# Conv stage of a two-group trunk: more depthwise taps and row products beside each gated chunk, the diagonal taps released earlier, one modulation group moved to the next stage

## The chip, the cores and the metric

The kernel runs on one NeuronCore of a Trainium2 chip. The metric is the device time of one execution in microseconds (us). Engines: TensorE (PE), VectorE (DVE), ScalarE (ACT), GpSimd (POOL), and the sync engine (SP), whose queue issues all DMAs.

## What is computed

A trunk of two layers, each with three sub-blocks, on 128 context tokens and 256 sample tokens of width 1024. Layer 0 has the Conformer convolution module as its middle block (stage 1 of six), layer 1 a DeltaNet mixer (stage 4); the others (0, 2, 3, 5) are SwiGLU blocks.

```
m = silu(cond) @ w_mod[l] + b_mod[l]              # 9 groups of 1024 columns a layer, 18 in all
x = LN(alpha*x + gate * block(x*(1 + scale) + shift))

def conv_module(h, ...):
    a = h @ w1 + b1
    a = a[..., :D_MODEL] * jax.nn.sigmoid(a[..., D_MODEL:])
    a = (dwconv_grid(a, dw) if on_grid else dwconv_seq(a, dw)) + dwb
    a = jax.nn.silu(layer_norm(a, lng, lnb))
    return a @ w2 + b2
```

The depthwise convolution has 31 taps. The context tokens are convolved along the sequence; of the sample grid (4 rows of 64), the first 512 channels along the rows, the other 512 down the columns.

## The kernel before

Channels lie on the partitions: eight *chunks* of 128 channels (KC = 8), 384 tokens in the free dimension. There is no scheduler; every engine runs a list written out by hand, with waits on semaphores.

**Products.** A weight *unit* is 1024 x 128. SP loads it into one of four slots of `w_raw` (`load_unit`, L355), ACT rounds it to `w_hi` (`upper_w`, L611), DVE makes the rest `w_lo` (`lower_w`, L830, called *lowering* here), and PE does three matmuls for each of 8 slices (L1236 to L1238). A slot is loaded again when its unit has been rounded and lowered.

**Modulation groups.** The 18 groups of `m` are spread over the program. SP loads eight slices of a group (`load_mod`, L361, four slots; each waits until PE has used the slice four before it), PE multiplies them (`mod_slice`, L1280, four matmuls each, L1284), DVE copies the sums out (`copy_mod`, L834, L837), PE turns them (`turn_mod`, L1288, L1293), and DVE adds the bias (`store_mod`, L839, L845). `MOD_BESIDE_IN` says how many groups lie beside the in-products of a SwiGLU stage, one to a round of two pairs of units; `MOD_BESIDE_GLU` and `MOD_BESIDE_TAPS` those of the Conv stage. All loads stand in one queue, in the order in which they were written.

**Conv stage.** *Gated chunks*: for each chunk PE computes two units (value and gate), ACT the sigmoid (L778), DVE the product of both (`glu`, L896, L900, L903). Four groups are spread over these chunks. The taps fall into three kinds. Those of the context tokens and columns are on DVE (`tap_step`, L921, adds at L913 and L916, one list `V_TAPS` for the seven chunks other than 3): `V_BESIDE_GLU` of them stand behind each gate, the rest behind the last. Those along the rows of chunks 0 to 2 are products on ACT (`row_product`, L762, L774), which POOL adds up (L518); a product may run four ahead of its add. `ROW_BESIDE_GLU` stand behind each sigmoid. Chunk 3 (`PE_CHUNK`) is convolved by PE with diagonal matrices that ACT makes (L789, PE L1567 and L1568). Among the taps of DVE and ACT stand the lowerings and roundings: at each chunk two units for two chunks later; beside chunks 6 and 7 these are the first four units of the out-projection, which SP loads behind the first four slices of the next group. Then follow the means over the channels (L1583), the variance, the norm and the out-projection.

PE's list between the last gated chunk and the means:

```
pe.wait_ge(glu_ready, KC + 1)
turn_mod(mod_in_chunk[1], MOD_BESIDE_GLU - 1)
for k in range(KC):
    mod_slice(mod_taps_chunk, 0, k)
for tap in range(TAPS):
    if tap % 16 == 1:
        turn_mod(mod_taps_chunk, tap // 16)
    if tap % 2:
        mod_slice(mod_taps_chunk, 1 + tap // 16, tap % 16 // 2)
    pe.wait_ge(diag_ready, tap + 1)
```

Of the kernel before, what the change touches and what calls it, by code (L numbers as in the profile page):

```python
# [13 lines left out]
KC = D // P  # L14
# [28 lines left out]


MOD_FIRST = 2
MOD_BESIDE_IN = {0: 3, 2: 4}
MOD_BESIDE_OUT = {3: 2}
MOD_BESIDE_GLU = 4
MOD_BESIDE_TAPS = 3
MOD_COLS = 32  # L50
MW = D // 4

# [1 line left out]
def program(nc, x_prompt, x_sample, state_delta, c, c_ctx, w_mod, b_mod, ln_g, ln_b, ffn_w_in, ffn_w_out,  # L54
# [5 lines left out]
    with ctx:  # L60
# [223 lines left out]
        sigm_ready = sem("sigm_ready")  # L284
# [26 lines left out]

        PE_CHUNK = KC // 2 - 1
        V_TAPS = [(o, tap) for o in range(KC) if o != PE_CHUNK for tap in range(TAPS)]
        V_BESIDE_GLU = 18
        ROW_TAPS = [(o, tap) for o in range(PE_CHUNK) for tap in range(TAPS)]
        ROW_BESIDE_GLU = 8

        def v_taps_done(o):
            return (TAPS + 1) * (o + 1 - (o > PE_CHUNK)) + (2 * GR - 1) * max(0, o + 1 - KC // 2)
# [33 lines left out]
        def _(sp):  # L353
# [45 lines left out]
            for s in range(stages):  # L399
                u0 = UNIT0[s]  # L400
                if is_ffn[s]:
                    if s in MOD_BESIDE_IN:
                        n = 0
                        if s == 0:
                            for half in range(2):
                                ffn_in_units(s, half, 4 * half, 0, which=range(4 * half))
                            n = 1
                        with sp.Fori(n, MOD_BESIDE_IN[s]) as i:
                            for half in range(2):
                                ffn_in_units(s, 2 * i + half, 4 * half, i)  # L410
                        for pair in range(2 * MOD_BESIDE_IN[s], FC // 2):
                            ffn_in_units(s, pair)
                    else:
                        with sp.Fori(0, FC // 2) as i:
                            ffn_in_units(s, i)
                    wv = ffn_of(s)[1].rearrange("(k p) m -> p k m", p=P)
                    with sp.Fori(0, 2) as i:
                        for q in range(12):
                            a, b = FFN_THIRDS[q % 3]
                            load_unit(u0 + 2 * FC + 12 * i + q, q % RING, wv[:, a:b, ds(i * (4 * P) + (q // 3) * P, P)], b - a)  # L420
                            for k in out_slices(s, q):
                                load_mod(mod_out_chunk[s], i, k)
                elif s == 1:
                    wv = cv_w1[0].rearrange("(k p) m -> p k m", p=P)
                    for n in range(2 * KC + 2):
                        i, j = n // 4, n % 4
                        if n < 2 * KC:
                            col = i * (2 * P) + (j % 2) * D + (j // 2) * P
                            load_unit(u0 + n, j, wv[:, :, col:col + P])
                        if n >= 2:  # L430
                            for k in (2 * (n - 2), 2 * (n - 2) + 1):
                                load_mod(mod_in_chunk[1], k // KC, k % KC)
                    wv = cv_w2[0].rearrange("(k p) m -> p k m", p=P)
                    for i in range(KC // 4):
                        for k in range(4):
                            load_mod(mod_taps_chunk, i, k)
                        for j in range(4):
                            load_unit(u0 + 2 * KC + 4 * i + j, j, wv[:, :, (4 * i + j) * P:(4 * i + j + 1) * P])
                        for k in range(4, KC):
                            load_mod(mod_taps_chunk, i, k)  # L440
                    for k in range(KC):
                        load_mod(mod_taps_chunk, MOD_BESIDE_TAPS - 1, k)
                elif s == 4:
                    wv = dn_w_in[0].rearrange("(k p) m -> p k m", p=P)
                    for j in range(RING):
                        load_unit(u0 + j, j, wv[:, :, j * P:(j + 1) * P])
                    sp.wait_ge(mean_ready, s)
                    sp.dma_start(w_ab[:, :, :], dn_w_in[0, :, DN_BLOCKS * P:].rearrange("(k p) m -> p k m", p=P)).then_inc(dn_small_in, 16)
                    sp.dma_start(dt_a[:, 0, :], dn_dt_bias[0].rearrange("d h -> (d h)").partition_broadcast(P)).then_inc(dn_small_in, 16)
                    sp.dma_start(dt_a[:, 1, :], dn_a_log[0].rearrange("d h -> (d h)").partition_broadcast(P)).then_inc(dn_small_in, 16)  # L450
                    sp.dma_start(norm_g[:, :], dn_norm_g.rearrange("a p -> p a")).then_inc(dn_small_in, 16)
                    with sp.Fori(1, DN_BLOCKS // 4) as i:
                        for j in range(4):
                            load_unit(u0 + 4 * i + j, j, wv[:, :, ds(i * (4 * P) + j * P, P)])
                    wv = dn_w_out[0].rearrange("(k p) m -> p k m", p=P)
                    for o in range(RING):
                        load_unit(u0 + DN_BLOCKS + o, o, wv[:, :, o * P:(o + 1) * P])
                    s_src = state_delta[0, 0].rearrange("d h k v -> k h d v")
                    s_dst = new_state[0, 0].rearrange("d h k v -> k h d v")
                    for h in range(H):  # L460
                        if h:
                            sp.wait_ge(state_out, 16 * h)
                        sp.wait_ge(head_done, h + 1)
                        sp.dma_start(s_old[:, :, :], s_src[:, h]).then_inc(state_in, 16)
                        sp.wait_ge(s_stored, 2 * h + 2)
                        sp.dma_start(s_dst[:, h], s_out[:, :, :]).then_inc(state_out, 16)
                    for o in range(RING, KC):
                        load_unit(u0 + DN_BLOCKS + o, o % RING, wv[:, :, o * P:(o + 1) * P])
# [360 lines left out]
        def _(dve):  # L829
# [58 lines left out]
            def conv_on_vector(u0):  # L888
# [50 lines left out]
                for o in range(KC):  # L939
                    glu(o)  # L940
                    for j in range(V_BESIDE_GLU):
                        if o % 2 and j == 3:
                            copy_mod(mod_in_chunk[1], o // 2)
                        if o % 2 == 0 and o and j == 12:
                            store_mod(mod_in_chunk[1], o // 2 - 1)
                        tap_step(*V_TAPS[V_BESIDE_GLU * o + j])
                        if j in (4, 9):
                            u = u0 + 2 * o + (j == 9) + RING
                            lower_w(u, u % RING)
                beside_taps = {0: (store_mod, mod_in_chunk[1], MOD_BESIDE_GLU - 1), 20: (copy_mod, mod_taps_chunk, 0), 26: (store_mod, mod_taps_chunk, 0),  # L950
                               38: (copy_mod, mod_taps_chunk, 1), 42: (store_mod, mod_taps_chunk, 1),
                               56: (copy_mod, mod_taps_chunk, 2), 60: (store_mod, mod_taps_chunk, 2)}
                for n, (o, tap) in enumerate(V_TAPS[V_BESIDE_GLU * KC:]):
                    if n in beside_taps:
                        take, g0, i = beside_taps[n]
                        take(g0, i)
                    tap_step(o, tap)
                deviation(1, conv, conv_mean, 1)
# [274 lines left out]
        def _(pe):  # L1233
# [269 lines left out]
            for s in range(stages):  # L1503
# [38 lines left out]
                elif s == 1:  # L1542
# [10 lines left out]
                                    mod_slice(mod_in_chunk[1], i, k)  # L1553
                            pe.wait_ge(glu_ready, 2 * i + q + 1)

                    pe.wait_ge(glu_ready, KC + 1)
                    turn_mod(mod_in_chunk[1], MOD_BESIDE_GLU - 1)
                    for k in range(KC):
                        mod_slice(mod_taps_chunk, 0, k)
                    for tap in range(TAPS):  # L1560
                        if tap % 16 == 1:
                            turn_mod(mod_taps_chunk, tap // 16)
                        if tap % 2:
                            mod_slice(mod_taps_chunk, 1 + tap // 16, tap % 16 // 2)
                        pe.wait_ge(diag_ready, tap + 1)
                        first, final = tap == 0, tap == TAPS - 1
                        pe.matmul(bank[2][:, 0:TP], diag[:, tap % 4], glu_seq[:, PE_CHUNK, tap:tap + TP], start=first, stop=final)  # L1567
                        pe.matmul(bank[3][:, 0:TS].rearrange("p (g w) -> p g w", w=GW), diag[:, tap % 4], glu_row[:, PE_CHUNK, :, tap:tap + GW],  # L1568
                                  start=first, stop=final).then_inc(diag_used, 1)
                    mod_slice(mod_taps_chunk, MOD_BESIDE_TAPS - 1, KC - 1)  # L1570
                    order = [o for o in range(KC - 1) if o != PE_CHUNK] + [PE_CHUNK, KC - 1]
                    for n, o in enumerate(order):
                        if o == PE_CHUNK:
# [59 lines left out]
```

## Time and profile before

| | us |
|---|---|
| median of three runs | 2059.43 |
| lowest and highest run | 2052.25 and 2059.69 |
| the profiled execution's own time | 2052.72 |
| its span in the trace | 2051.0 |
| PE busy in the span | 1923.5 |
| DVE busy | 1031.0 |
| ACT busy | 797.7 |
| POOL busy | 302.8 |

The Conv stage's own part runs from about 370 to 582 us of the span. A busy PE is not PE at its peak, since matmuls are pipelined. A timeline row gives the start, the length, the engine, the line and the operation with its tiles, a count where several are merged, and in brackets the engine's idle time ahead of it with what ended it. "square" in a row of L837 or L1293 is the buffer that a modulation group passes through.

### The profile page before, as it was taken

The numbers are of one execution on the slowest core, as the hardware profiler recorded it, in microseconds if no ns is written. First come the engines' busy times: TensorE is split into PE (matmuls) and PEld (weight loads), VectorE is DVE, ScalarE is ACT, GpSimd is POOL, SyncE is SP. The second block draws the span as 40 slices with busy tenths as digits, with TensorE's granted clock in tenths as the row PEclk, the third lists the DMA queues.
The fourth block names the chain that finished last, engine by engine and source line by source line (L and its number), as shares of the span: only waits on it lengthen the run. The fifth ranks groups of instructions, "written<-read, shape, count | busy, mean of one in ns | idle before, by whom it ended". The sixth has DMA issues, their size and how long they took to land.

```text
span 2051.0 us, 32835 instructions
## 1 busy us (share of the span) xinstructions
PE 1923.5 (94%) x11932; PEld 1754.7 (86%) x11932; DVE 1031.0 (50%) x1819; ACT 797.7 (39%) x1279; POOL 302.8 (15%) x378
## 2 busy tenths in 40 slices
PE   5999999976889999999999999998999989999998
PEld 2989998763778899989999879977888868899997
DVE  2534446977673334464443367734444445544444
ACT  1323323534553344244443245453343342444422
POOL 1100001745430000021000014002121113200000
PEclk7999999997999999999999999999999999999999
DMA  8674443776137754433446643410000012244441
GB/s 287 208 224 117 122 139 120 241 241 222 40 114 224 226 159 132 127 91 103 127 131 189 188 106 104 132 52 8 5 10 5 8 46 72 84 130 123 127 131 40
DMA packets 369963, 254.15 MB, mean 124 GB/s; under 512 B 9716, under 2 KB 350308, under 8 KB 369892
## 3 DMA queue, kind: packets, MB, share of 16 engines
q1 hardware_dynamic: 369891, 253.21, 41.0%
q8 instruction: 44, 0.72, 0.1%
q14 instruction: 28, 0.22, 0.0%
HBM read 250.55 MB, written 2.62 MB: 123 GB/s over the span
## 4 chain that ended last, share of the span: by engine, by line
PE 77%; DVE 11%; issue 7%; DMA 2%; ACT 1%; SPq 1%; POOL 1%; DVEq 0%; ACTq 0%; POOLq 0%
PE bank L1236 22%; PE bank L1238 22%; PE bank L1237 21%; PE bank L1284 3%; DVE h_full L867 2%; DMA mod_raw<-in_w_mod 1%; DVE r L875 1%; DVE rstd L885 1%; DVE h_full L881 1%; PE bank L1433 1%; DVE r L1214 1%; POOL h_lo L499 1%; PE bank L1400 1%; PE bank L1410 1%; PE bank L1448 1%
## 5 line engine op out<-in xcount | busy, mean ns | idle before, releaser
L1236 PE MATMUL bank<-h_hi,w_hi 128*128 128x384 f32 x1920 | 654.9, 341 | 24.3 <-POOL h_lo L499 21.4
L1238 PE MATMUL bank<-h_hi,w_lo 128*128 128x384 f32 x1920 | 644.0, 335 | 0.0
L1237 PE MATMUL bank<-h_lo,w_hi 128*128 128x384 f32 x1920 | 643.6, 335 | 0.0
L832 DVE TENSOR_TENSOR w_lo<-w_raw,w_hi 128x1024 fp32r<-128x1024 f32 x336 | 430.7, 1304 | 240.6 <-ACT w_hi L616 237.8
L616 ACT ACTIVATE w_hi<-w_raw 128x1024 fp32r<-128x1024 f32 x336 | 344.3, 1051 | 323.8 <-PE bank L1238 260.0
L1236 PEld LDWEIGHTS bank<-h_hi,w_hi 128*128 128x128 f32 x1920 | 361.6, 188 | 59.1 <-issue 31.8
L1237 PEld LDWEIGHTS bank<-h_lo,w_hi 128*128 128x128 f32 x1920 | 362.0, 189 | 0.0
L1238 PEld LDWEIGHTS bank<-h_hi,w_lo 128*128 128x128 f32 x1920 | 361.5, 188 | 0.0
L1236 PE MATMUL bank<-act_hi,w_hi 128*128 128x384 f32 x704 | 237.9, 338 | 0.0
L1238 PE MATMUL bank<-act_hi,w_lo 128*128 128x384 f32 x704 | 236.1, 335 | 0.0
L1237 PE MATMUL bank<-act_lo,w_hi 128*128 128x384 f32 x704 | 236.0, 335 | 0.0
L1142 DVE TENSOR_TENSOR act_full<-silu_g,bank 128x384 f32<-128x384 f32 x88 | 48.8, 554 | 354.6 <-ACT silu_g L748 354.6
L603 POOL TENSOR_TENSOR r_sum<-r_sum,r 128x384 f32<-128x384 f32 x42 | 45.5, 1082 | 1080.2 <-DVE r L1174 1080.2
L748 ACT ACTIVATE silu_g<-bank 128x384 f32<-128x384 f32 x88 | 43.3, 492 | 396.0 <-PE bank L1238 396.0
L1236 PEld LDWEIGHTS bank<-act_hi,w_hi 128*128 128x128 f32 x704 | 132.1, 188 | 6.6 <-issue 6.6
L1237 PEld LDWEIGHTS bank<-act_lo,w_hi 128*128 128x128 f32 x704 | 132.1, 188 | 0.0
L1238 PEld LDWEIGHTS bank<-act_hi,w_lo 128*128 128x128 f32 x704 | 132.1, 188 | 0.0
L1284 PE MATMUL bank<-mod_raw,cond 128*32 128x256 f32 x1152 | 91.0, 420 | 10.4 <-DMA mod_raw<-in_w_mod 10.3
L1068 DVE COPY_PREDICATED h_full<-masks,bank 128x192 f32<-128x192 int8 x96 | 38.1, 397 | 111.7 <-issue 110.8
L518 POOL TENSOR_TENSOR conv<-conv,row_prod 128x256 f32<-128x256 f32 x90 | 81.2, 902 | 64.1 <-ACT row_prod L774 54.1
L1144 DVE TENSOR_TENSOR act_lo<-act_full,act_hi 128x384 f32 (+1 forms) x88 | 49.2, 559 | 71.1 <-ACT act_hi L750 71.1
L1261 PEld LDWEIGHTS bank<-ident,mean_w 128*128 128x128 f32 x436 | 59.3, 204 | 24.5 <-ACT square L626 14.9
(257 smaller groups left out, 2005.4 us busy)
## 6 DMA issues: line engine op xcount, KB each, us to landing
w_raw<-in_ffn_w_in SPq DMA_DIRECT2D x176, 512.0 KB, 4.7
mod_raw<-in_w_mod SPq DMA_DIRECT2D x144, 512.0 KB, 5.3
w_raw<-in_ffn_w_out SPq DMA_DIRECT2D x64, 448.0 KB, 3.8
w_raw<-in_ffn_w_out SPq DMA_DIRECT2D x32, 512.0 KB, 4.0
w_raw<-in_dn_w_in SPq DMA_DIRECT2D x32, 512.0 KB, 4.0
w_raw<-in_cv_w SPq DMA_DIRECT2D x24, 512.0 KB, 7.6
w_raw<-in_dn_w_out SPq DMA_DIRECT2D x8, 512.0 KB, 4.1
out<-x_rows SPq DMA_DIRECT2D x6, 256.0 KB, 2.1
```

The costliest lines, as they stand in the source:

```text
L518: pool.tensor_tensor(out, out, row_prod[:, n % 4], ALU.add).then_inc(tap_g, 1)
L603: pool.tensor_tensor(r_sum[:, :], r_sum[:, :], r[:, o], ALU.add).then_inc(r_summed, 1)
L616: act.activation(w_hi[:, slot], w_raw[:, slot], ACT.Copy).then_inc(w_hi_ready, 1)
L748: act.activation(silu_g[:, q], bank[2 + q][:, 0:T], ACT.Silu).then_inc(silu_ready, 1)
L832: dve.tensor_tensor(w_lo[:, slot], w_raw[:, slot], w_hi[:, slot].bitcast(F32), ALU.subtract).then_inc(w_lo_ready, 1)
L1142: dve.tensor_tensor(act_full[:, q], silu_g[:, q], bank[q][:, 0:T], ALU.mult).then_inc(act_ready, 1)
L1144: dve.tensor_tensor(act_lo[:, ds(2 * pair + q, 1)], act_full[:, ds(q, 1)], act_hi[:, ds(2 * pair + q, 1)].bitcast(F32), ALU.subtract).then ...
L1236: pe.matmul(ps, w_hi[:, w_slot, k], a_hi, start=start, stop=False)
L1237: pe.matmul(ps, w_hi[:, w_slot, k], a_lo, start=False, stop=False)
L1238: return pe.matmul(ps, w_lo[:, w_slot, k], a_hi, start=False, stop=stop)
L1261: pe.matmul(bank[7][:, 0:P], mean_w[:, :], ident[:, :], start=True, stop=True)
L1284: mm = pe.matmul(mod_ps[MOD_COLS * j:MOD_COLS * (j + 1), :], cond[:, k, :], mod_raw[:, k % 4, MW * j:MW * (j + 1)], start=(k == 0), stop=( ...
```

## The change

Beside each gated chunk stand 23 tap steps on DVE (18 before) and 11 row products on ACT (8 before). PE no longer waits for the gate of chunk 7 and then computes a whole group ahead of the diagonal taps: it waits for the gate of chunk 3 and the last sigmoid, and starts the taps; the turn of the fourth group stands at tap 4, the slices of the fifth group at taps 5 to 12, its turn at tap 20, the slices of the sixth at taps 21 to 28. The Conv stage carries six groups (seven before), stage 2 five (four before). DVE's copies and stores move to match.

```diff
-MOD_BESIDE_IN = {0: 3, 2: 4}
+MOD_BESIDE_IN = {0: 3, 2: 5}
 MOD_BESIDE_OUT = {3: 2}
 MOD_BESIDE_GLU = 4
-MOD_BESIDE_TAPS = 3
+MOD_BESIDE_TAPS = 2
...
-        V_BESIDE_GLU = 18
+        V_BESIDE_GLU = 23
...
-        ROW_BESIDE_GLU = 8
+        ROW_BESIDE_GLU = 11
...
                         for k in range(4, KC):
                             load_mod(mod_taps_chunk, i, k)
-                    for k in range(KC):
-                        load_mod(mod_taps_chunk, MOD_BESIDE_TAPS - 1, k)
...
-                        if o % 2 and j == 3:
+                        if o % 2 and j == 1:
                             copy_mod(mod_in_chunk[1], o // 2)
...
-                beside_taps = {0: (store_mod, mod_in_chunk[1], MOD_BESIDE_GLU - 1), 20: (copy_mod, mod_taps_chunk, 0), 26: (store_mod, mod_taps_chunk, 0),
-                               38: (copy_mod, mod_taps_chunk, 1), 42: (store_mod, mod_taps_chunk, 1),
-                               56: (copy_mod, mod_taps_chunk, 2), 60: (store_mod, mod_taps_chunk, 2)}
+                beside_taps = {0: ((store_mod, mod_in_chunk[1], MOD_BESIDE_GLU - 1),), 4: ((copy_mod, mod_taps_chunk, 0),), 8: ((store_mod, mod_taps_chunk, 0),),
+                               26: ((copy_mod, mod_taps_chunk, 1),), 30: ((store_mod, mod_taps_chunk, 1),)}
                 for n, (o, tap) in enumerate(V_TAPS[V_BESIDE_GLU * KC:]):
-                    if n in beside_taps:
-                        take, g0, i = beside_taps[n]
+                    for take, g0, i in beside_taps.get(n, ()):
                         take(g0, i)
                     tap_step(o, tap)
...
-                    pe.wait_ge(glu_ready, KC + 1)
-                    turn_mod(mod_in_chunk[1], MOD_BESIDE_GLU - 1)
-                    for k in range(KC):
-                        mod_slice(mod_taps_chunk, 0, k)
+                    pe.wait_ge(glu_ready, PE_CHUNK + 2)
+                    pe.wait_ge(sigm_ready, KC)
                     for tap in range(TAPS):
-                        if tap % 16 == 1:
-                            turn_mod(mod_taps_chunk, tap // 16)
-                        if tap % 2:
-                            mod_slice(mod_taps_chunk, 1 + tap // 16, tap % 16 // 2)
+                        if tap == 4:
+                            turn_mod(mod_in_chunk[1], MOD_BESIDE_GLU - 1)
+                        if 5 <= tap < 5 + KC:
+                            mod_slice(mod_taps_chunk, 0, tap - 5)
+                        if tap == 20:
+                            turn_mod(mod_taps_chunk, 0)
+                        if 21 <= tap < 21 + KC:
+                            mod_slice(mod_taps_chunk, 1, tap - 21)
                         pe.wait_ge(diag_ready, tap + 1)
...
-                    mod_slice(mod_taps_chunk, MOD_BESIDE_TAPS - 1, KC - 1)
```

`glu_ready` starts at 1, so chunk o is gated at o + 2. Of DVE's 217 steps, 184 now stand beside the gated chunks (144 before) and 33 behind them (73 before).

PE's list where the last gated chunk ends (its last slices are the first row), before:

```order
L1284 MATMUL bank<-mod_raw,cond 32x256 x8
L1293 MATMUL bank<-ident,square 128x128 x2
L1284 MATMUL bank<-mod_raw,cond 32x256 x32
L1567 MATMUL bank<-glu_seq,diag 128x128
L1568 MATMUL bank<-glu_row,diag 128x256
L1293 MATMUL bank<-ident,square 128x128 x2
L1284 MATMUL bank<-mod_raw,cond 32x256 x4
L1567 MATMUL bank<-glu_seq,diag 128x128
L1568 MATMUL bank<-glu_row,diag 128x256
L1567 MATMUL bank<-glu_seq,diag 128x128
L1568 MATMUL bank<-glu_row,diag 128x256
```

and with the change (the lines of the file stand 2 to 4 lower there: L1280 is the slices, L1289 the turn, L1565 and L1566 the diagonal taps):

```order
L1280 MATMUL bank<-mod_raw,cond 32x256 x8
L1565 MATMUL bank<-glu_seq,diag 128x128
L1566 MATMUL bank<-glu_row,diag 128x256
L1565 MATMUL bank<-glu_seq,diag 128x128
L1566 MATMUL bank<-glu_row,diag 128x256
L1565 MATMUL bank<-glu_seq,diag 128x128
L1566 MATMUL bank<-glu_row,diag 128x256
L1565 MATMUL bank<-glu_seq,diag 128x128
L1566 MATMUL bank<-glu_row,diag 128x256
L1289 MATMUL bank<-ident,square 128x128 x2
L1565 MATMUL bank<-glu_seq,diag 128x128
L1566 MATMUL bank<-glu_row,diag 128x256
```

The turn and the 32 slice matmuls have moved from ahead of the first diagonal tap to behind the fourth, and a slice now stands ahead of each tap there.

ACT's list from the sigmoid of chunk 6 to the first diagonals, before (L616 is the rounding of an out-projection unit):

```order
L778 ACTIVATE sigm<-bank,params 128x384
L774 ACTIVATE row_prod<-glu_row,params 128x256 x2
L616 ACTIVATE w_hi<-w_raw 128x1024
L774 ACTIVATE row_prod<-glu_row,params 128x256 x4
L616 ACTIVATE w_hi<-w_raw 128x1024
L774 ACTIVATE row_prod<-glu_row,params 128x256 x2
L778 ACTIVATE sigm<-bank,params 128x384
L774 ACTIVATE row_prod<-glu_row,params 128x256 x2
L616 ACTIVATE w_hi<-w_raw 128x1024
L774 ACTIVATE row_prod<-glu_row,params 128x256 x4
L616 ACTIVATE w_hi<-w_raw 128x1024
L769 ACTIVATE conv<-glu_row,params 128x256
```

and with the change (L776 the sigmoid, L772 the row products, L614 the rounding, L787 the diagonals):

```order
L776 ACTIVATE sigm<-bank,params 128x384
L772 ACTIVATE row_prod<-glu_row,params 128x256 x2
L614 ACTIVATE w_hi<-w_raw 128x1024
L772 ACTIVATE row_prod<-glu_row,params 128x256 x4
L614 ACTIVATE w_hi<-w_raw 128x1024
L772 ACTIVATE row_prod<-glu_row,params 128x256 x5
L776 ACTIVATE sigm<-bank,params 128x384
L772 ACTIVATE row_prod<-glu_row,params 128x256 x2
L614 ACTIVATE w_hi<-w_raw 128x1024
L772 ACTIVATE row_prod<-glu_row,params 128x256 x4
L614 ACTIVATE w_hi<-w_raw 128x1024
L772 ACTIVATE row_prod<-glu_row,params 128x256 x5
```

Behind the first rounding stand 20 row products ahead of the first diagonal instead of 14 (one of the 14 is L769, which starts a chunk's sum).

## Rows read from the trace of the kernel before

**Rows 1.** by stretch: PE, PEld, DVE, ACT, POOL busy, clock, DMA, GB/s
```profile
370.00:450.00 80.00, 78.01 (x600) 65.27 (x598) 73.95 (x152) 36.91 (x69) 49.48 (x51) 1.00 0.81 270
...
450.00:472.00 22.00, 0.36 (x2) 0.29 (x2) 14.85 (x28) 13.13 (x26) 12.44 (x14) 0.55 0.52 143
...
457.10:469.20 12.10, 0.00 (x0) 0.00 (x0) 12.05 (x21) 10.13 (x20) 10.10 (x11) 0.50 0.32 79
...
483.00:492.00 9.00, 5.21 (x22) 2.87 (x22) 8.97 (x33) 1.61 (x4) 1.03 (x2) 0.67 1.02 311
...
492.00:523.00 31.00, 30.86 (x236) 18.65 (x236) 13.64 (x33) 19.20 (x51) 20.17 (x25) 0.98 0.71 226
```

**Rows 2.** timeline of PE: gated chunks and the idle time behind them
```profile
405.91 0.41 PE L1236 MATMUL bank<-h_hi,w_hi 128*128 128x384 f32 x1 [1.33 <-issue]
...
426.55 1.07 PE L1284 MATMUL bank<-mod_raw,cond 128*32 128x256 f32 x16
...
427.71 0.41 PE L1236 MATMUL bank<-h_hi,w_hi 128*128 128x384 f32 x1
...
448.35 1.07 PE L1284 MATMUL bank<-mod_raw,cond 128*32 128x256 f32 x16
...
471.64 0.66 PE L1293 MATMUL bank<-ident,square 128*128 128x128 f32 x2 [22.21 <-DVE square L837]
```

**Rows 3.** timeline of DVE: gates of chunks 0 and 6, a lowering, taps
```profile
371.43 0.35 DVE L896 SCALAR_TENSOR_TENSOR glu_seq<-bank,params,sigm 128x128 f32<-128x128 f32 x1 [4.62 <-POOL glu_row L588]
...
426.40 1.21 DVE L832 TENSOR_TENSOR w_lo<-w_raw,w_hi 128x1024 fp32r<-128x1024 f32 x1
...
443.14 0.34 DVE L896 SCALAR_TENSOR_TENSOR glu_seq<-bank,params,sigm 128x128 f32<-128x128 f32 x1
...
481.09 0.34 DVE L916 SCALAR_TENSOR_TENSOR tap_odd<-glu_seq,params,tap_odd 128x128 f32<-128x128 f32 x1
...
481.35 0.34 DVE L916 SCALAR_TENSOR_TENSOR conv<-glu_seq,params,conv 128x128 f32<-128x128 f32 x1
```

**Rows 4.** timeline of ACT: first out-projection unit, first diagonals
```profile
456.03 1.06 ACT L616 ACTIVATE w_hi<-w_raw 128x1024 fp32r<-128x1024 f32 x1 [18.32 <-DMA w_raw<-in_cv_w]
...
468.66 0.68 ACT L789 ACTIVATE diag<-ident,params 128x128 f32<-128x128 f32 x2
```

**Rows 5.** timeline of POOL: row adds, DVE busy and then idle
```profile
457.57 17.11 POOL L518 TENSOR_TENSOR conv<-conv,row_prod 128x256 f32<-128x256 f32 x16 [18.33 <-ACT row_prod L774]
...
496.95 1.59 POOL L518 TENSOR_TENSOR conv<-conv,row_prod 128x256 f32<-128x256 f32 x2 [0.49 <-ACT row_prod L774]
```

**Rows 6.** timeline of the sync queue: loads of the first out-projection units
```profile
449.95 5.79 SPq L358 DMA_DIRECT2D w_raw<-in_cv_w  x4
```

**Rows 7.** timeline of PE: diagonal taps, means, last mean
```profile
482.82 0.49 PE L1567 MATMUL bank<-glu_seq,diag 128*128 128x128 f32 x2
...
487.54 0.66 PE L1293 MATMUL bank<-ident,square 128*128 128x128 f32 x2 [3.79 <-DVE square L837]
...
522.62 4.78 PE L1583 MATMUL bank<-conv,mean_w 128*128 128x384 f32 x14
...
527.88 2.05 PE L1261 MATMUL bank<-ident,mean_w 128*128 128x128 f32 x16 [0.27 <-DVE mod L845]
...
532.08 0.91 PE L1583 MATMUL bank<-conv,mean_w 128*128 128x384 f32 x2 [2.14 <-DVE conv L935]
```

**Rows 8.** stage 2: a round with a group, two silu rows of ACT
```profile
727.10:765.90 38.80, 38.80 (x260) 35.19 (x261) 14.40 (x18) 14.24 (x19) 0.00 (x0) 1.00 0.57 172
...
765.90 0.49 ACT L748 ACTIVATE silu_g<-bank 128x384 f32<-128x384 f32 x1 [3.60 <-PE bank L1238]
...
782.54 0.49 ACT L748 ACTIVATE silu_g<-bank 128x384 f32<-128x384 f32 x1 [3.37 <-PE bank L1238]
```

**Rows 9.** waits, 370 to 540 us: total, times, longest
```profile
DVE square L837 <- PE bank L1284: 17.3, 2, 11.7
...
DVE w_lo L832 <- ACT w_hi L616: 11.6, 1, 11.6
```

## The prediction

> **What bounds the kernel now.** I read the views in this order: the page's chain of waits (TensorE's split products nearly everywhere), then the view by stretch for the Conv stage, then the timeline of each engine there, then the waits, and last stage 2. All times are us from the span's start.
>
> The stage has four phases. *Gated chunks*, 370 to 449: TensorE (PE) computes 78.0 of 80 us, VectorE (DVE) 74.0 of 80 [rows 1]. The reader should see two engines that are both full. PE starts the product of chunk 6 at 427.71, when its own slices end (426.55 + 1.07 = 427.62) and DVE's lowering of the second unit of that chunk ends (426.40 + 1.21 = 427.61); at 405.91 it has already waited 1.33 [rows 2, 3]. So DVE has no slack to give. *The turn*, 449.42 (448.35 + 1.07) to 482.8: PE idles 22.2 us until DVE has copied the fourth modulation group, which stands in DVE's queue behind the gate of chunk 7 [rows 2]. DVE had stopped for 11.6 us on the first out-projection unit: its load is issued only at 449.95, behind slice loads that wait for PE's last slices; ScalarE (ACT) rounds it from 456.03 to 457.09 [rows 4, 6, 9]. *Taps on PE*, 482.82 to 522.6, with a stop of 3.79; DVE is mostly idle here, 17.3 us of it waiting for slices [rows 7, 9]. *Tail*: channel means from 522.62, last mean done at 532.08 + 0.91 = 532.99 [rows 7].
>
> **The change, step by step.** I follow the path that then sets the end.
>
> 1. *End of the gated chunks.* What matters is DVE's work ahead of the lowering that releases chunk 6. It grows by 5 tap steps in each of four chunks, 20 in all, at 0.26 (starts 481.09 and 481.35, GpSimd (POOL) idle) [rows 3]: 5.3. With them come three column adds at about 0.29 and one even/odd sum at 0.3: 1.2. Then the row products: 11 beside each chunk, so POOL has made about 60 adds by then instead of 38, 22 more. What does a POOL add cost DVE? From 457.1 to 469.2 POOL makes 11 adds and DVE's 21 instructions take 12.05 [rows 1]; the same list (two lowerings at 1.14 apart, 13 taps, three column adds, a sum, a store) would take 6.9 without POOL, so 0.47 an add. From the gate of chunk 0 (371.43) to that of chunk 6 (443.14) [rows 3] I count 49.3 of DVE work at POOL-free prices, 2.7 of start-up and 48 adds in 71.7, so 0.41 an add. I take 0.43: 9.5. Together 16.0; the last pair of chunks starts at 443.7.
> PE now idles some 6.7 us ahead of that pair, since the pair before it, held up in the same way to about 412 instead of 405.91, ends near 437. In the trace a pause of 3.79 (to 487.54) left PE at 1.2 of its 2.4 GHz: the granted clock is 0.67 in that stretch, and at 492 it is back [rows 1, 7]. About 4.4 us at the half clock lose 2.2; bounds 0 and 2.7. The pair itself takes 449.42 - 427.71 = 21.7 as before [rows 2]. End of the gated chunks: 467.6, 18.2 later.
> 2. *First out-projection unit.* The order of the sync engine's queue is unchanged there: 449.42 to the end of rounding at 457.09 is 7.7 [rows 2, 4, 6]. Now 475.3. DVE reaches its lowering at about 467, so its stop shrinks from 11.6 to some 8.
> 3. *Row products ahead of the diagonals.* Behind that rounding ACT has 9 + 11 = 20 row products (it had 6 + 8) and only then the first diagonal. Products run four ahead of POOL, so 16 adds must pass, at 17.11 / 16 = 1.07 with DVE busy [rows 5]: 17.1. With half a us for the first product, and 0.8 for the last product and the diagonal, PE's first tap comes at 493.7. It was possible at 468.66 before [rows 4]. This is what is late next in place of the wait for chunk 7's gate, which the diff removes: the new waits of PE (chunk 3's gate, last sigmoid) are met by 484, the diagonal is not. The turn of PE is thus 26.1 instead of 33.4.
> 4. *Taps.* 482.82 to 522.62 less the stop is 36.0 for 31 taps, 16 slices and two turns, with about the same spell at half clock as I expect now [rows 7]. The change has 31 taps, 16 slices and two turns too. But slices 4 to 7 of a group are loaded only when slices 0 to 3 have gone, and the first slice now comes at tap 5, one tap apart: a load takes 5 to 6, four taps with slices take 5.6, so I add 1.2 for each group. 38.4: the taps end at 532.1. The new copy at step 4 of DVE's rest and the store at step 8 hold DVE until the slices of tap 12 and the turn at tap 20; behind them only 29 steps of chunk 7 are queued, some 9 us, and they are through before tap 28. Cover for that: PE's own taps. If PE were faster, DVE would be next.
> 5. *Tail.* Seven means 4.8, turn 0.4, store 0.3, the warm-up 2.05, the last mean 0.91: 8.5, for 10.4 before, as only three tap steps, not sixteen, stand behind the last store, and the warm-up hides them [rows 7]. The conv mean is ready at 540.6 against 533.0: **+7.6**.
> 6. *Stage 2.* One more two-pair round carries a group. Such a round takes 38.8, a plain pair 782.54 - 765.90 = 16.64, so two of them 33.3 [rows 8]: **+5.5**. PE is busy for 38.80 of 38.80 in the round, so nothing hides this, and nothing waits for a load: the group's eight loads, which move here from the end of the Conv stage, lie beside that work and cost nothing. Without that cover PE would wait for slices as it does at the taps.
>
> The out-projection and later stages don't change. Sum 7.6 + 5.5 = +13.1 on the profiled execution's 2052.72: 2065.8. The three runs have a median of 2059.43, 6.7 above it, and one at 2052.25; I put the forecast a third of that higher, **2068**.
>
> **A rule against the row.** The row shows DVE losing 0.43 to 0.47 for a POOL add, while an add that takes 0.80 alone (1.59 for two) takes 1.07 [rows 1, 5]: some blocking on both sides, about half of an add. The Trainium skill, SBUF — State Buffer, "Who interferes with whom", says more: a DVE instruction with two SBUF inputs contends with a GpSimd one that reads SBUF, and "the other **fully blocks**" for the whole instruction. By the measured price the 22 adds give 9.5; by full blocking, an add's 0.80 each, they give 17.6. I go by the row, which is this very mix, and keep the other as a rival.
>
> **Rivals.**
> *A, full price of an add.* If POOL's adds, now almost without pause up to chunk 3, each cost DVE their whole 0.80, the gated chunks end 8.1 later: 2065.8 + 8.1 = 2073.9, about 2076 with the same third. For it: the higher value (0.47) comes from the stretch where POOL ran without pause. Against: even there it was not 0.80.
> *B, the stretch is smaller.* Price 0.27 an add (what a POOL add itself loses, 1.07 - 0.80 [rows 5]), no clock loss, no load waits: 3.6 + 2.2 + 2.4 less, so +4.9 or 2057.6, within 0.5% of before. For it: PE and DVE may settle in step. Against: DVE's 16 us have to go somewhere, and PE's last pair of chunks follows it in series.
> *C, faster.* One mechanism: the place is POOL's chain of 16 adds behind the out-projection unit, and the condition is that the gated chunks hardly grow. Every us of growth E reaches the end; the rest of the sum is 13.1 - 18.2 = -5.1, so the total is E - 5.1 and it turns at E = 5.1. With E = 3, adds at 0.80 instead of 1.07 (4.3 less) and taps without load waits (2.4 less): 3 - 5.1 - 6.7 = -8.8; with PE at full clock all through the taps (2.7 less) -11.5: 2041.2. For it: DVE idles 11.6, and 17.3 for slices, in this stage [rows 9], and PE 22.2 [rows 2]; a schedule that conserved work would get them back. Against: they are idle times of later phases; the work is moved ahead of a point up to which DVE has no idle time.
> *D, nothing happens.* It would be so if something reordered the code back; nothing does, as the lists of instructions beside the diff show. No chance of its own.
>
> **How the numbers follow.** Half a per cent, 10.3 us, is about what a measurement of this kernel can tell from no change. The forecast's own case 0.42 and A 0.13 lie above it: slower 0.55 (the forecast case is only 3 us past that bound, so this is not more). B and the lower edge of my sum: same 0.35. C: 0.10. Unknown costs: down 8.2 (B) and 4.3 more if POOL's 16 adds run at 0.80, up 8.1 (A) and 3.4 if the unit's load lands as late as the slowest ones. From 2065.8 that is 2053 to 2077; the 6.7 between the executions above that, and part of C below, take it to 2049 to 2081.
>
> **What would show it.** Right: PE idle ahead of chunks 4 and 6 by 5 us and more, ended by DVE's lowering; the last product of chunk 7 at about 467; the first out-projection unit rounded at 475; PE idle 25 us ahead of its first tap and released by ACT's diagonal, not DVE's copy; taps 36 to 39 long; DVE stopped at its copies of the last two groups; five rounds of 38.8 in stage 2. Wrong: if the gated chunks end before 455, step 1 fails, and with it the sign; if the first tap comes right after the last sigmoid, step 3 does; if the conv mean is ready before 523, C holds.

## The result

| | before | changed |
|---|---|---|
| median, us | 2057.56 (2052.25 to 2059.69, 4 runs) | 2071.68 (2071.41 to 2072.1, 4 runs) |
| ratio, 95% interval | | 1.0073 (1.0051 to 1.0094) |
| profiled execution and its span | 2052.72, 2051.0 | 2071.41, 2069.7 |

The change makes the kernel 0.73% slower, some 15 us. Forecast were 2068 us, in a range of 2049 to 2081, with 0.55 on slower.

### The profile page after: what moved, and what is told of

Its sections match the earlier page's. It is cut to its first block, busy times and chain, and to the rows that moved or that the text cites. A ratio compares the mean times of both kernels' runs of the same rounds, so it can differ in the third digit from the quotient of the medians.

```text
span 2069.7 us, 32921 instructions
## 1 busy us (share of the span) xinstructions
PE 1930.6 (93%) x11932; PEld 1761.0 (85%) x11932; DVE 1038.5 (50%) x1819; ACT 801.5 (39%) x1279; POOL 305.5 (15%) x378
## 4 chain that ended last, share of the span: by engine, by line
PE 76%; DVE 10%; issue 8%; DMA 2%; ACT 2%; POOL 1%; SPq 0%; DVEq 0%; ACTq 0%; POOLq 0%
PE bank L1232 22%; PE bank L1234 21%; PE bank L1233 21%; PE bank L1280 3%; DVE h_full L865 2%; DMA mod_raw<-in_w_mod 1%; DVE rstd L883 1%; PE bank L1429 1%; DVE r L1210 1%; DVE conv L914 1%; PE bank L1257 1%; DVE r L873 1%; POOL h_lo L497 1%; PE bank L1566 1%; POOL conv L516 1%
## 5 line engine op out<-in xcount | busy, mean ns | idle before, releaser
L1232 PE MATMUL bank<-h_hi,w_hi 128*128 128x384 f32 x1920 | 657.3, 342 | 38.5 <-POOL h_lo L497 21.4
L614 ACT ACTIVATE w_hi<-w_raw 128x1024 fp32r<-128x1024 f32 x336 | 344.2, 1050 | 315.3 <-PE bank L1234 260.0
L1232 PEld LDWEIGHTS bank<-h_hi,w_hi 128*128 128x128 f32 x1920 | 363.1, 189 | 75.5 <-issue 48.2
L1232 PE MATMUL bank<-act_hi,w_hi 128*128 128x384 f32 x704 | 237.9, 338 | 0.0
L1232 PEld LDWEIGHTS bank<-act_hi,w_hi 128*128 128x128 f32 x704 | 132.1, 188 | 6.6 <-issue 6.6
L1280 PE MATMUL bank<-mod_raw,cond 128*32 128x256 f32 x1152 | 87.6, 406 | 10.4 <-DMA mod_raw<-in_w_mod 10.4
L516 POOL TENSOR_TENSOR conv<-conv,row_prod 128x256 f32<-128x256 f32 x90 | 83.8, 931 | 73.1 <-ACT row_prod L772 61.5
```

The source lines that it names most:

```text
L516: pool.tensor_tensor(out, out, row_prod[:, n % 4], ALU.add).then_inc(tap_g, 1)
L614: act.activation(w_hi[:, slot], w_raw[:, slot], ACT.Copy).then_inc(w_hi_ready, 1)
L1232: pe.matmul(ps, w_hi[:, w_slot, k], a_hi, start=start, stop=False)
L1280: mm = pe.matmul(mod_ps[MOD_COLS * j:MOD_COLS * (j + 1), :], cond[:, k, :], mod_raw[:, k % 4, MW * j:MW * (j + 1)], start=(k == 0), stop=( ...
```

## The profile after

Where the time lies, by the starts of the seven square roots that end the norms (L628 before, L626 now), one after each stage and one in the Conv stage:

| stretch | before | changed | difference |
|---|---|---|---|
| start to the norm of stage 0 | 350.60 | 351.34 | +0.74 |
| to the conv norm | 189.60 | 198.76 | **+9.16** |
| to the norm of stage 1 (out-projection) | 50.86 | 50.88 | 0.0 |
| stage 2 | 316.88 | 322.39 | **+5.51** |
| stage 3 | 308.24 | 308.52 | +0.3 |
| stage 4 (DeltaNet) | 525.96 | 528.99 | +3.03 |
| stage 5 | 294.92 | 294.85 | -0.1 |

The two stretches that the diff touches carry +14.7. The 3 us of stage 4 are not the change's: the seven kernels tried below, with the same code there, take 526.5 to 531.3 for it, and the profiled execution of before had the shortest of all.

The timeline of TensorE (PE) through the Conv stage of the changed kernel answers to [rows 2] and [rows 7] (L1232 is the product, L1280 the slices, L1565 the diagonal taps, L1580 the means):

```profile
414.65 0.66 PE L1232 MATMUL bank<-h_hi,w_hi 128*128 128x384 f32 x1 [9.18 <-issue]
...
444.63 0.66 PE L1232 MATMUL bank<-h_hi,w_hi 128*128 128x384 f32 x1 [6.35 <-issue]
...
467.53 1.07 PE L1280 MATMUL bank<-mod_raw,cond 128*32 128x256 f32 x16
...
494.45 0.77 PE L1565 MATMUL bank<-glu_seq,diag 128*128 128x128 f32 x2 [25.85 <-ACT diag L787]
...
508.41 0.64 PE L1280 MATMUL bank<-mod_raw,cond 128*32 128x256 f32 x8 [0.25 <-DMA mod_raw<-in_w_mod]
...
509.84 0.64 PE L1280 MATMUL bank<-mod_raw,cond 128*32 128x256 f32 x8
...
525.31 1.08 PE L1280 MATMUL bank<-mod_raw,cond 128*32 128x256 f32 x8 [2.79 <-DMA mod_raw<-in_w_mod]
...
527.91 1.08 PE L1280 MATMUL bank<-mod_raw,cond 128*32 128x256 f32 x8
...
535.02 4.68 PE L1580 MATMUL bank<-conv,mean_w 128*128 128x384 f32 x14
...
540.18 2.05 PE L1257 MATMUL bank<-ident,mean_w 128*128 128x128 f32 x16 [0.27 <-DVE mod L843]
...
542.07 0.81 PE L1580 MATMUL bank<-conv,mean_w 128*128 128x384 f32 x2
```

Where PE had one wait of 1.33 in the gated chunks, it now has two, 9.18 and 6.35, ahead of chunks 4 and 6. The last slices end at 467.53 + 1.07 = 468.60 instead of 449.42. Then it idles 25.85 until ACT's diagonal. (Before, it idled 22.21 until DVE's copy, and eight slices stood between that and the first tap.) The taps last from 494.45 to 535.02, the last mean ends at 542.88 instead of 532.99. "issue" stands for a wait that the view can't name; DVE's timeline names it:

```profile
442.79 1.74 DVE L830 TENSOR_TENSOR w_lo<-w_raw,w_hi 128x1024 fp32r<-128x1024 f32 x1
...
476.46 1.23 DVE L830 TENSOR_TENSOR w_lo<-w_raw,w_hi 128x1024 fp32r<-128x1024 f32 x1 [10.21 <-ACT w_hi L614]
```

The lowering that releases chunk 6 ends at 442.79 + 1.74 = 444.53, and PE starts at 444.63. DVE's stop at the first out-projection unit has shrunk from 11.6 [rows 9] to 10.2 only. ACT and GpSimd (POOL) behind it, answering to [rows 4] and [rows 5] (L614 is the rounding, L787 the diagonals, L516 POOL's adds):

```profile
475.37 1.06 ACT L614 ACTIVATE w_hi<-w_raw 128x1024 fp32r<-128x1024 f32 x1 [18.48 <-DMA w_raw<-in_cv_w]
...
493.92 1.26 ACT L787 ACTIVATE diag<-ident,params 128x128 f32<-128x128 f32 x4
```
```profile
481.68 16.70 POOL L516 TENSOR_TENSOR conv<-conv,row_prod 128x256 f32<-128x256 f32 x16 [0.43 <-POOL conv L516]
```

From the end of PE's last slices to the end of that rounding 7.83 pass (7.7 before); from there to PE's first tap 18.0, nearly all of it POOL at 16.70 / 16 = 1.04 an add. The sync engine's queue, answering to [rows 6] (L365 loads slices of a group, L358 units; the length of a row is the time over which its loads were issued):

```profile
469.13 6.02 SPq L358 DMA_DIRECT2D w_raw<-in_cv_w  x4
...
510.97 7.41 SPq L358 DMA_DIRECT2D w_raw<-in_cv_w  x4
518.42 3.64 SPq L365 DMA_DIRECT2D mod_raw<-in_w_mod  x4
```

The first out-projection unit is issued at 469.13, half a us behind PE's last slices, as before. By stretch (columns as in [rows 1]):

```profile
371.00:451.00 80.00, 64.34 (x461) 55.13 (x461) 78.71 (x144) 45.26 (x84) 63.50 (x66) 0.89 0.70 231
...
414.00:420.00 6.00, 5.35 (x20) 5.38 (x21) 5.97 (x13) 1.53 (x3) 5.18 (x6) 0.59 0.01 2
...
470.00:494.00 24.00, 0.00 (x0) 0.00 (x0) 17.51 (x35) 13.71 (x26) 14.51 (x17) 0.57 0.45 128
...
494.00:535.00 41.00, 37.51 (x256) 22.44 (x257) 22.18 (x67) 13.81 (x37) 8.43 (x9) 0.88 0.62 205
...
775.80:814.60 38.80, 38.80 (x260) 35.18 (x261) 14.40 (x18) 14.23 (x18) 0.00 (x0) 1.00 0.55 169
```

In the first 80 us PE is busy for 64.3 instead of 78.0, DVE for 78.7. From 414 to 420, after the wait of 9.18, PE's granted clock is 0.59. From 470 to 494 PE does nothing at all. The last line is the fifth round of stage 2: 38.80, PE full.

## The experiments

The Conv stage starts a few us earlier or later from one execution to the next (its first sigmoid at 370.35 in the kernel before). Where two kernels' points in the trace are compared, that difference is taken off, and the text says "shifted". Totals are ratio times the median of before in the same session.

### The group alone

The kernel before with the seventh group of the Conv stage moved to stage 2:

```diff
-MOD_BESIDE_IN = {0: 3, 2: 4}
+MOD_BESIDE_IN = {0: 3, 2: 5}
-MOD_BESIDE_TAPS = 3
+MOD_BESIDE_TAPS = 2
...
-                        if tap % 2:
+                        if tap % 2 and tap < 16:
                             mod_slice(mod_taps_chunk, 1 + tap // 16, tap % 16 // 2)
```

(and without its loads, its copy and its store).

> The kernel before with one part of the change alone: the seventh modulation group of the Conv stage goes to stage 2 (five rounds there), nothing else moves. My theory (each part of the sum adds up along one serial path): stage 2 longer by 5.5 us; the taps on PE lose eight slices, some 6 us, and DVE then ends the taps at about 523 instead of 532; conv mean about 524.5 instead of 533.0; total about -3 us against before (-1 to -6). Rival (the slices beside the taps were hidden behind DVE, so moving them gives nothing back): conv mean unchanged within 2 us, total +4 to +6.

Measured: ratio 0.9991 (0.9981 to 1.0001), so -1.9 us (-3.9 to +0.2). The way to the conv norm takes 182.44, 7.2 less than before, stage 2 takes 322.53, 5.6 more. PE's timeline at the means:

```profile
517.21 1.45 PE L1578 MATMUL bank<-conv,mean_w 128*128 128x384 f32 x4
```

They begin at 517.21 instead of 522.62 [rows 7]. The conv mean is ready at 525.77, where 524.5 was expected. So the slices beside the taps were on the path, and in the trace moving a group gives 1.6 more back than it costs; the interval of the total just takes in no change. This part of the change is not what made the kernel slower.

### 18 steps and 8 products with the rest of the change

```diff
-        V_BESIDE_GLU = 23
+        V_BESIDE_GLU = 18
-        ROW_BESIDE_GLU = 11
+        ROW_BESIDE_GLU = 8
```

and DVE's copies and stores at 8, 28, 60, 68 of the 73 steps left.

> The changed kernel with 18 tap steps and 8 row products beside each gated chunk as before, keeping the early diagonal taps and the moved group (DVE's copies and stores set to steps 8, 28, 60 and 68 of the 73 that are left). My theory (the growth of the gated chunks is what costs): gated chunks end at 449 to 451, first diagonal tap at about 469.5 directly behind ACT's diagonal, conv mean 514 to 519, total -8 to -13 us against before, so 22 to 27 below the changed kernel. Rival (the new order of PE's list is what costs, with turns and slices inside the taps): conv mean not before 530, total 0 or slower than before.

Measured: ratio 0.9961 (0.9948 to 0.9974), -8.0 us (-10.7 to -5.3). PE's timeline:

```profile
408.76 0.41 PE L1232 MATMUL bank<-h_hi,w_hi 128*128 128x384 f32 x1 [1.31 <-issue]
...
472.05 0.77 PE L1565 MATMUL bank<-glu_seq,diag 128*128 128x128 f32 x2 [19.78 <-ACT diag L787]
...
502.55 0.91 PE L1280 MATMUL bank<-mod_raw,cond 128*32 128x256 f32 x8 [2.49 <-DMA mod_raw<-in_w_mod]
...
518.71 2.77 PE L1257 MATMUL bank<-ident,mean_w 128*128 128x128 f32 x16 [2.14 <-DVE mod L843]
```

The wait ahead of chunk 4 is 1.31 again, the gated chunks end at 452.28 (shifted 449.4), the first tap comes at 472.05 (shifted 469.2), released by the diagonal. So the rival falls: PE's new order with the moved group is good in itself, and the two constants are the loss. The conv mean is ready at 522.77 (shifted 519.9), a little later than the 514 to 519 that I expected: DVE's 73 steps now end last. The store of the last group comes so late that PE waits 2.14 for it.

### Each constant by itself

The changed kernel with 8 row products, and with 18 tap steps (the copies and stores as in the one above):

```diff
-        ROW_BESIDE_GLU = 11
+        ROW_BESIDE_GLU = 8
```

> The changed kernel with 8 row products beside each gated chunk, still 23 tap steps. Theory with a POOL add costing DVE 0.43 us: only the 6.5 us of step 1 that are DVE's own work stay, so the gated chunks end at 456 to 458, the first tap comes at about 476 behind 14 row products, total -2 to -6 us against before. Rival A (a POOL add costs DVE its whole 0.80 us) expects the same gated end here, but a drop against the changed kernel of 17 us or more at that point instead of about 12. Rival (row products are free): gated end near 468 as in the changed kernel.

```diff
-        V_BESIDE_GLU = 23
+        V_BESIDE_GLU = 18
```

> The changed kernel with 18 tap steps beside each gated chunk, still 11 row products. Price of a POOL add by itself: with 0.43 us each for 22 more adds the gated chunks end at 459 to 461 (0.80 each: 467; 0.27 each: 455.5). First tap about 26 us later, 485 to 487, conv mean about 532, total +3 to +8 us against before. Rival (row products are free for DVE): gated end 449 to 451 and a total below before.

PE's timeline in the first (tap steps only):

```profile
410.77 0.66 PE L1232 MATMUL bank<-h_hi,w_hi 128*128 128x384 f32 x1 [4.84 <-issue]
...
435.79 0.41 PE L1232 MATMUL bank<-h_hi,w_hi 128*128 128x384 f32 x1 [0.89 <-issue]
...
458.81 1.07 PE L1280 MATMUL bank<-mod_raw,cond 128*32 128x256 f32 x16
...
479.93 0.77 PE L1565 MATMUL bank<-glu_seq,diag 128*128 128x128 f32 x2 [20.05 <-ACT diag L787]
```

and in the second (row products only):

```profile
408.75 0.41 PE L1232 MATMUL bank<-h_hi,w_hi 128*128 128x384 f32 x1 [2.87 <-issue]
...
435.19 0.66 PE L1232 MATMUL bank<-h_hi,w_hi 128*128 128x384 f32 x1 [4.75 <-issue]
...
458.66 1.07 PE L1280 MATMUL bank<-mod_raw,cond 128*32 128x256 f32 x16
...
485.91 0.77 PE L1565 MATMUL bank<-glu_seq,diag 128*128 128x128 f32 x2 [26.18 <-ACT diag L787]
```

From the first sigmoid to the end of the gated chunks it takes:

| steps, products | us | more than before |
|---|---|---|
| 18, 8 (before) | 79.07 | |
| 18, 8 with the new order | 79.06 | 0.0 |
| 23, 8 | 88.17 | +9.1 |
| 18, 11 | 88.92 | +9.9 |
| 23, 11 (the change) | 97.50 | +18.4 |

The two add up to 19.0, against 18.4 together. Each starts chunk 6 about 7 later (shifted 434.4 and 434.7 against 427.71) and loses the rest behind it. With 8 products POOL has made 38 adds by then, as before, so those 6.7 are the tap steps' own. With 11 it has made 54, 16 more, for 7.0: **0.44 us an add**. In the changed kernel it is 58, 20 more, and the start has moved by 16.2; less the steps' 6.7 that is 0.47. Another explanation would be that ACT, with 11 products to make, rounds later and DVE waits for it. The traces rule it out: from its first gate to the lowering that releases chunk 6, DVE never waits for another engine in any of these kernels. In the kernel before it takes 56.18 for its instructions there (371.43 to 427.61), and with 11 products 63.19 for the same ones (371.89 to 435.08); they run longer.

The Trainium skill, SBUF — State Buffer, "Who interferes with whom", says of such a meeting that the other engine "**fully blocks**". If that were DVE for an add's whole 0.80 [rows 5], the 16 would have given 12.8. The measurement decides: rather more than half of an add.

Totals: 0.9994 (0.9980 to 1.0008), -1.2 us, for the first, where I had expected -2 to -6 (its stretches of the trace say -8.4 up to the conv norm and +5.5 in stage 2); 1.0042 (1.0026 to 1.0059), +8.6 us, for the second, just above the +3 to +8 that I expected (its stretches say -0.6 and +5.5; stage 4 is 5.3 longer than in the profiled execution of before). The first was missed at other points too: its gated chunks end at a shifted 458.5, its first tap comes at 478.6 and not at about 476, and at the end of the gated chunks three products less are worth 9.3 (97.50 - 88.17), not about 12.

### The out-projection's loads taken out of the chain

In three kernels SP loads the first four units of the out-projection earlier: two ahead of the last two pairs of slice loads of the fourth group, two right behind them. They no longer stand behind the loads that wait for PE's last slices, only behind earlier ones; the lowerings that they wait for are long done. In the fastest version below the first is issued at 440.33, where it was 449.95 [rows 6].

```diff
+                        if n >= 2 * KC:
+                            load_unit(u0 + n, j, w2[:, :, j * P:(j + 1) * P])
                         if n >= 2:
                             for k in (2 * (n - 2), 2 * (n - 2) + 1):
                                 load_mod(mod_in_chunk[1], k // KC, k % KC)
+                    for j in range(2, 4):
+                        load_unit(u0 + 2 * KC + j, j, wv[:, :, j * P:(j + 1) * P])
```

On the changed kernel:

> The changed kernel with the first four out-projection units ahead of or between the last slice loads of the fourth group in the sync engine's queue, so they no longer wait for PE's last slice. Theory (a serial path: gated chunks, load of that unit, 16 POOL adds, diagonals, taps): ACT's stop of 18.5 us and DVE's of 10.2 vanish, POOL works on from 456, the first diagonal tap comes at 479 to 483 instead of 494.45 while the gated chunks still end at 468, conv mean at 527 to 531 instead of 542.9, total 12 to 15 us below the changed kernel and within 3 us of the kernel before. Rival (the taps are bound by the slices or by DVE, so an earlier start is lost in stops): conv mean within 4 us of the changed kernel's.

On the version with 18 steps, 8 products and the new order:

> 18 tap steps, 8 row products, new order of PE's taps, group in stage 2, and the early loads of the out-projection units. Theory: first tap at 458 to 462, taps 38 to 41 us long, then DVE's 73 remaining steps end at 504 to 508 and become the bound; conv mean 507 to 512; total -16 to -21 us against before, the fastest of all. Rival (DVE is the bound already in the version without early loads, and its stop only moves): conv mean 518 or later, total -8 to -12.

On the kernel before:

> The kernel before with those early loads alone. Theory: PE's wait of 22.2 us for the copy of the fourth group falls to about 9, because DVE's stop of 11.6 us ahead of chunk 7's gate was its cause; conv mean 520 to 524 instead of 533.0; total -9 to -13 us. Rival (the wait of 22 us is set by the amount of DVE's work, not by the load): PE's wait stays above 18 us, total within 4 us of before.

| on | ratio to before (interval) | us | first tap | conv mean (not shifted) |
|---|---|---|---|---|
| the change | 1.0012 (1.0003 to 1.0021) | +2.5 | 479.33 | 525.90 |
| 18, 8, new order | **0.9918** (0.9904 to 0.9932) | **-16.9** | 457.16 | 509.11 |
| before | 0.9953 (0.9938 to 0.9969) | -9.7 | 473.62 | 522.35 |

PE's timeline on the changed kernel, at the end of its idle time (L1571 is the diagonal tap):

```profile
479.33 0.76 PE L1571 MATMUL bank<-glu_seq,diag 128*128 128x128 f32 x2 [10.51 <-ACT diag L793]
...
511.11 0.64 PE L1286 MATMUL bank<-mod_raw,cond 128*32 128x256 f32 x8 [1.67 <-DMA mod_raw<-in_w_mod]
```

The idle time falls from 25.85 to 10.51 with the gated chunks still 97.2 long, and what is saved there reaches the end: the conv mean is ready at 525.90, earlier than the 527 to 531 expected. So the path runs through the load, not only past it. On the kernel before PE waited for DVE's copy:

```profile
462.50 0.66 PE L1299 MATMUL bank<-ident,square 128*128 128x128 f32 x2 [12.23 <-DVE square L843]
```

12.23 instead of 22.21: of that wait, the one which the change set out from, ten us were DVE's stop for a load, and the rest DVE's work (I had expected about 9 to be left). The mean is at 521.5 (shifted), as expected. And in the fastest version:

```profile
446.50 1.06 ACT L620 ACTIVATE w_hi<-w_raw 128x1024 fp32r<-128x1024 f32 x1 [3.73 <-DMA w_raw<-in_cv_w]
...
457.16 0.77 PE L1571 MATMUL bank<-glu_seq,diag 128*128 128x128 f32 x2 [5.24 <-ACT diag L793]
...
506.41 2.05 PE L1263 MATMUL bank<-ident,mean_w 128*128 128x128 f32 x16 [2.14 <-DVE mod L849]
```

ACT still waits 3.73 for a unit, but 18 no more, and PE idles 5.24 ahead of the taps. The first tap comes earlier than expected (shifted 454.6 against 458 to 462), and the taps last 42.1, a little longer. At the end PE waits 2.14 for DVE's last store: DVE's work is the bound there. 2038.57 us as a median is below both kernels.

Set against the same kernel without the early loads, the way to the conv norm shrinks by 17.6 on the change, 13.0 on the version with 18 and 8, and 11.5 on the kernel before, in the profiled executions. The totals give 12.5 (+2.5 for +15.0), 8.9 (-16.9 for -8.0) and 9.7. They are the surer numbers, since they rest on several executions; where the others lose the difference, no trace shows.

## Why the prediction was right

*Step 1, end of the gated chunks.* Forecast +18.2, measured +18.4 between first sigmoid and last slice. Its parts hold as well: 6.5 for the steps was 6.7; the start of chunk 6 moved by 16.2 (16.0). The count of adds was a little high (20 more, not 22) and the price a little low (0.43 for a measured 0.47); the two errors cancel, which is luck. The pair of chunks ahead of it was held up to 414.65, not to about 412, but chunk 6 waits for DVE and not for that pair, so it cost nothing. The loss of clock: the product of chunk 6 takes 10.84 from 444.63 (to 455.47) where it took 8.59, so 2.25 (2.2). That the constants caused it, and not something else in the change, is shown by the four kernels that vary them.

*Step 2*: 7.83 for 7.7. DVE's stop was 10.2, not 8; it costs nothing, since ACT's chain is longer.

*Step 3*: 18.0 from rounding to first tap for 18.4, and PE released by ACT's diagonal. In the kernel with 8 products 14 of them stand there, and the whole way from the last slice to the first tap is 20.05 instead of 25.85. This is the wait that took the place of the one removed.

*Step 4, the taps*, was too small: 40.6 instead of 38.4. I had given each group 1.2 for its loads. The first waited 0.25, the second 2.79, together 3.0 for 2.4, and the second wait brought PE to the half clock:

```profile
525.00:532.00 7.00, 6.69 (x35) 2.95 (x36) 0.00 (x0) 1.20 (x3) 0.52 (x1) 0.54 0.39 155
```

At a granted clock of 0.54 a slice with its tap takes 2.6 (525.31 to 527.91) instead of 1.43 (508.41 to 509.84). Three such pairs last until 532.37, 7.06 for 4.29: some 2.8 on top of the wait. The 36.0 that the step started from held one spell at the half clock, worth about as much, some 2.7 (5.43 at a granted clock of 0.50 in the kernel before, from 487.54 to 492.97). The changed kernel has two: this one, and one behind the long idle time, where four taps take 4.1 (494.45 to 498.57) instead of 2.6 (0.66 each at the full clock, as from 512.49 to 513.15). So the step counted one spell where there were two. By these figures, an estimate, the one behind the long idle time costs 1.5, and the waits take 0.6 more than allowed; together that is nearly the whole 2.2.

The step was right that the second group waits for its slice 4, whose load has to wait until slice 0 has gone; in the first group it was slice 6 that came late, by 0.25. It overlooked what stands ahead of that load in the queue: four units of the out-projection, issued from 510.97 on, so that slice 4 is issued only at 518.42 (slice 0 was through at 517.39), and PE starts on it at 525.31, 6.9 later, where a load was reckoned at 5 to 6.

*Step 5, the tail*: 7.9 from the first mean on, for 8.5; each part was a little shorter than reckoned.

*Step 6, stage 2*: +5.51 for 5.5.

*The sum*: +14.7 in the two stretches for +13.1; the difference is step 4, less what steps 3 and 5 had too much. Against the medians +14.1, so 2071.7 and not 2068. The third of the spread that I had added to the profiled execution's time was not enough: that execution had a short stage 4, and the medians were the better basis.

*The rivals.* A (whole price of an add) is refuted by the kernels with one constant each. B (smaller stretch) too, in each of its three terms. C, faster: its condition, gated chunks that hardly grow, is what the version with 18 and 8 has, and there the kernel is faster by 8.0 (14 products and not 20 stand ahead of its diagonals, which is part of that); the mechanism was right, and the change did not meet its condition. I had looked for C's gain in POOL's chain. More lay one step ahead of it, in the load which starts that chain and for which no rival had a price.

## What to carry to other kernels

When work of a full engine is moved ahead of a point that another engine waits for, count it there at its contended price, whatever idle time the engine has later on; a wait that is removed is worth only what the next releaser behind it allows. Ask of a long stop first what its own cause is: here ten of 22 us were a weight load that stood in one queue behind loads with a later condition, and moving the load alone was worth at least about as much as the best arrangement of the arithmetic without it (9.7 us against 8.0, with intervals that overlap). An idle time of a few us on PE can cost the clock after it as well.

## What the runs showed of the hardware

POOL's adds cost DVE 0.44 to 0.47 us each (two SBUF inputs on both sides), and themselves go from 0.80 to 1.04 or 1.07.

Not expected in its size: a wait of 2.79 us that ended at 525.31 was enough to leave PE at 1.2 GHz (granted clock 0.54 from 525 to 532), which cost some 2.8 us more. Waits of 2.35 us (the fastest version), 2.49 us (version 18/8 of the new order) and 2.09 us (11 products, ending at 516.54) did the same for a shorter time: the granted clock is 0.70 from 490.66 to 494.66, 0.57 from 502.50 to 506.50 and 0.58 from 516.50 to 520.50. Waits of 0.25, 1.33 and 1.67 left it at 1.00. The length of the last wait alone doesn't tell: in the kernel before one of 1.78, ending at 479.28 with another of 1.00 just ahead of it, was followed by 0.50 from 479.3 to 482.7. After the waits of 9.18 and 6.35 the next product of 48 matmuls took 10.51 and 10.84 instead of 8.59.
